# A ring of expert weights and four units beside it: the units given to expert 12 in place of expert 1

### Which function is being tuned?

```python
def moe(h, lp):
    xt = h.reshape(B * T, D)                                  # 256 x 1024
    logits = (xt @ lp['router_w'] + lp['router_b'])
    top_v, top_i = lax.top_k(logits, TOP_K)                   # 4 of 32
    top_w = jax.nn.softmax(top_v, axis=-1)
    combine = jnp.sum(one_hot(top_i, N_EXPERTS) * top_w[..., None], axis=1)
    out = zeros
    for e in range(N_EXPERTS):
        gu = xt @ lp['expert_w_gu'][e] + lp['expert_b_gu'][e]         # 1024 x 2048
        glu = jnp.minimum(gu[:, :D_FF], SWIGLU_LIMIT)
        lin = jnp.clip(gu[:, D_FF:], -SWIGLU_LIMIT, SWIGLU_LIMIT)
        act = glu * jax.nn.sigmoid(SWIGLU_ALPHA * glu) * (lin + 1.0)
        out = out + combine[:, e:e + 1] * (act @ lp['expert_w_down'][e] + lp['expert_b_down'][e])
    return out
```

### What does the change do?

The units outside the ring hold expert 12. Experts 0 to 11 go through the ring alone, on TensorE in one loop. Behind expert 12 follow `list_mm` and `down_bias` (and VectorE's part of them), which stood behind expert 19, and then a loop for the rest. What is loaded before the mixture has the same size and the same place in the order.

```diff
-MIDDLE = 20
+MIDDLE = 12
...
         def once_half(u, i):
 
-            src = unit_src(1, u)
+            src = unit_src(MIDDLE, u)
...
+        with sp.Fori(1, MIDDLE) as it:
+            expert(it, it)
         for u in range(NU):
-            sp.wait_ge(S("chunk_used"), u + 1)
-            expert_unit(2 if u in ONCE else 1, u)
+            sp.wait_ge(S("chunk_used"), (MIDDLE - 1) * NU + u + 1)
+            expert_unit(MIDDLE + 1 if u in ONCE else MIDDLE, u)
         for u in range(NU - len(ONCE)):
-            sp.wait_ge(S("chunk_used"), NU + u + 1)
-            expert_unit(2, u)
-        with sp.Fori(3, NE - 1) as it:
+            sp.wait_ge(S("chunk_used"), MIDDLE * NU + u + 1)
+            expert_unit(MIDDLE + 1, u)
+        with sp.Fori(MIDDLE + 2, NE - 1) as it:
             expert(it, it)
...
         pe.wait_ge(S("slot1_full"), 16 * (FRONT_USES[1] + 1))
-        expert(0, ahead=0)
-        expert(1, from_once, once_in)
-        with pe.Fori(2, MIDDLE) as it:
-            expert(it)
+        with pe.Fori(0, MIDDLE) as it:
+            expert(it, ahead=0)
+        expert(MIDDLE, from_once, once_in)
 
         list_mm()
         down_bias()
-        with pe.Fori(MIDDLE, NE - 1) as it:
+        with pe.Fori(MIDDLE + 1, NE - 1) as it:
             expert(it)
...
-        with dve.Fori(0, MIDDLE) as it:
+        with dve.Fori(0, MIDDLE + 1) as it:
             expert(it, it, it + 1)
...
-        with dve.Fori(MIDDLE, NE - 1) as it:
+        with dve.Fori(MIDDLE + 1, NE - 1) as it:
             expert(it, it, it + 1)
```

### What does the profiler show before the change?

How to read it: one execution, slowest core, us unless ns; L and a number is a source line. 1 busy time by engine, 2 the same in 40 slices (tenths; PEclk the granted TensorE clock), 3 DMA queues, 4 the chain that set the end, 5 groups by cost and what they waited for, 6 DMA issues and landing times.

```text
span 1267.5 us, 16769 instructions
## 1 busy us (share of the span) xinstructions
PE 1205.0 (95%) x6737; PEld 565.8 (45%) x6737; DVE 381.8 (30%) x839; ACT 195.5 (15%) x364; POOL 35.2 (3%) x78
## 2 busy tenths in 40 slices
PE   5999999999999999999999999999999999999997
PEld 2777789988433333333333333333333333333332
DVE  1676983253422121222211121111212212122112
ACT  2340213201112111111111111111111111111102
POOL 3000210030000000000000000000000000000000
PEclk9999999999999999999999999999999999999999
DMA  9998321397895999999999999999999999999995
GB/s 347 343 323 293 101 71 71 108 372 291 321 429 231 430 430 430 427 427 430 429 430 425 428 430 430 429 426 429 429 430 428 426 429 430 429 429 426 429 429 211
DMA packets 67168, 464.22 MB, mean 366 GB/s; under 512 B 7959, under 2 KB 31150, under 8 KB 42046
## 3 DMA queue, kind: packets, MB, share of 16 engines
q1 hardware_dynamic: 64254, 458.19, 87.9%
q0 software_dynamic: 1504, 4.75, 1.1%
q10 hardware_dynamic: 1376, 0.79, 0.2%
HBM read 462.37 MB, written 1.34 MB: 366 GB/s over the span
## 4 chain that ended last, share of the span: by engine, by line
PE 55%; DMA 42%; DVE 1%; SPq 1%; issue 1%; ACT 0%; DVEq 0%
DMA ring<-in_expert_w_gu 40%; PE bank L1313 21%; PE bank L1361 6%; PE bank L693 4%; PE bank L718 4%; PE bank L1153 2%; PE bank L1213 2%; PE bank L1245 2%; DMA ring<-in_w_mod 2%; PE bank L1374 1%; PE bank L645 1%; PE bank L833 1%; PE bank L1263 1%; PE bank L1034 1%; PE bank L1067 1%
## 5 line engine op out<-in xcount | busy, mean ns | idle before, releaser
L1313 PE MATMUL bank<-ring,gate 128*64 128x512 f32 x2016 | 457.5, 609 | 31.6 <-DMA ring<-in_expert_w_gu 30.8
L1313 PEld LDWEIGHTS bank<-ring,gate 128*64 128x64 f32 x2016 | 143.8, 140 | 341.2 <-issue 290.8
L1361 PE MATMUL bank<-ring,pmT 128*64 128x512 f32 x992 | 219.7, 595 | 3.0
L2161 DVE TENSOR_SCALAR gate<-bank 128x512 f32<-128x512 f32 x32 | 22.1, 692 | 389.4 <-PE bank L1313 389.4
L1361 PEld LDWEIGHTS bank<-ring,pmT 128*64 128x64 f32 x992 | 70.7, 137 | 130.5 <-issue 130.3
L1681 ACT ACTIVATE corr<-gate 128x512 f32<-128x512 f32 x32 | 20.1, 630 | 662.8 <-DVE gate L2161 662.8
L2177 DVE TENSOR_TENSOR kk<-bank,spare 128x512 f32<-128x512 f32 x32 | 22.1, 692 | 229.0 <-PE bank L1361 229.0
L1245 PE MATMUL bank<-bt,vt 128*64 128x512 f32 x264 | 63.3, 599 | 0.2 <-DVE vt L2093 0.2
L693 PE MATMUL bank<-hnT,ring 128*128 128x256 f32 x256 | 55.9, 379 | 0.0
L718 PE MATMUL bank<-hnT,ring 128*128 128x256 f32 x240 | 54.9, 383 | 0.1
L693 PEld LDWEIGHTS bank<-hnT,ring 128*128 128x128 f32 x256 | 48.5, 190 | 6.5
(11 more groups left out here) (380 smaller groups left out, 1005.8 us busy)
## 6 DMA issues: line engine op xcount, KB each, us to landing
ring<-in_expert_w_gu SPq DMA_DIRECT2D x125, 2048.0 KB, 20.6
ring<-in_expert_w_down SPq DMA_DIRECT2D x62, 2048.0 KB, 21.6
ring<-in_w_mod SPq DMA_DIRECT2D x24, 1024.0 KB, 11.0
ring<-in_w_in SPq DMA_DIRECT2D x17, 1024.0 KB, 9.8
ring<-in_w_o SPq DMA_DIRECT2D x4, 1024.0 KB, 7.1
more<-in_expert_w_down SPq DMA_DIRECT2D x2, 1024.0 KB, 7.3
ring<-in_w_pool_out SPq DMA_DIRECT2D x2, 1024.0 KB, 6.8
ring<-in_w_rwkv_out SPq DMA_DIRECT2D x2, 1024.0 KB, 13.8
```

What stands on the lines that cost most here:

```text
L1313: last = mm(b[h * SLOTS:(h + 1) * SLOTS, :], xg[:, 2 * (u % 2) + i, u // 2, :], w(u, i, j)[:, h * 512:(h + 1) * 512], start=False, stop=(u ...
L1361: last = mm(DN[h * SLOTS:(h + 1) * SLOTS, :], actT[:, i, u, :], w(GU_UNITS + u, i // 2, i % 2)[:, h * 512:(h + 1) * 512], start=(u == 0 an ...
L2161: v.tensor_scalar(gsb, banks[4][:, :], LIMIT, None, ALU.min).then_inc(S("g_ready"), 1)
```

### What were the times without the change?

| | before |
|---|---|
| time, median of 3 runs | 1268.81 us (1268.28 to 1272.02) |
| profiled execution: time, span | 1269.42 us, 1267.5 us |
| TensorE busy (matmul) | 1205.0 us, 95% of the span |
| gate/up matmuls L1313 | 457.5 us; idle before them 31.6 us, of it 30.8 us until a transfer of `expert_w_gu` |
| down matmuls L1361 | 219.7 us; idle before them 3.0 us |
| moved by DMA | 464.22 MB, mean 366 GB/s |
| chain that ended last, by engine | TensorE 55%, DMA 42% |

### What happened to the run time?

About level: a run takes 0.26% less time than it did.

| | before | after |
|---|---|---|
| time, median of 15 runs each | 1269.8 us (1268.28 to 1274.5) | 1266.36 us (1262.98 to 1270.48) |
| ratio, with its 95% interval | | 0.9974 (0.9962 to 0.9986) |
| profiled execution: time, span | 1269.42 us, 1267.5 us | 1267.22 us, 1264.9 us |
| idle before gate/up matmuls until a transfer | 30.8 us | 28.8 us |

The kernel became faster by about 3.3 us by the ratio (1.8 to 4.8 by the interval; the medians differ by 3.4 us). The forecast was 6.4 us, taken from the 1268.81 us of the first three runs before; from the median of fifteen, 1269.8 us, the forecast time is 7.4 us away. The time lies within the range that was given, but the gain is about half of what was forecast, or less.

What follows compares the result with a forecast made beforehand. Weight transfers were taken as the bound, each queue standstill paid at the end: 1268.8 us less the 14.7 us hole at expert 1 plus a new 8.3 us hole behind expert 12 gives 1262.4 us, 8 times in 10 within 1259 to 1268.

Steps and rivals of the forecast that it cites:

- transfers set the pace: From about expert 8 on, six units of 2 MB take 29.40 us per expert, against 27.16 us of TensorE work.
- the end stays bound by transfers: The stock from the new hole is used up some five experts later, so transfers still bound the end.
- the hole beside expert 1: Queue standstill between 370 and 560 us while expert 1 frees no ring slot; 14.7 us, removed by the change.
- the hole comes back behind expert 12: The queue stands still again where expert 12 is fed from the outside units; about 8.3 us.
- the size of this new hole: From a full ring at about W + 48 to flowing data at W + 56.3, about 8.3 us.
- The start of expert 13: Expert 13 starts at W + 50.9 us, W being the arrival of expert 11's fourth unit.
- the use of the first unit: Expert 13's first unit is free 3.5 us after its start; data flow some 2 us after that.
- the last data: Ten more units fill the ring until about W + 48 us, W being the arrival of expert 11's fourth unit.
- the start of the sum: The time of the kernel before from which the forecast counted, 1268.8 us.
- The way to slower that was named: Some 1.3 us from freed slot to data exposed at each of the first 12 experts, 15 us, about 1278 us; slower: 0.05.

Runs made afterwards that it cites:

- the kernel with list and bias apart: The changed kernel with list and bias product moved back behind expert 19, outside units still with expert 12; 1260.69 us, ratio 0.9932 to the kernel before.
- the kernel with the split units: Outside units 2 and 3 given to expert 8, 4 and 5 to expert 14, list and bias behind expert 19; 1255.18 us, ratio 0.9883 to the kernel before.

### Why was the prediction right in its mechanism and wrong in its size?

The main cause: the change replaces a 14.7 us hole, a stretch in which the weight queue has no free place to fill and carries nothing, by one of 11.0 us behind expert 12, and saves the difference, 3.7 us. Some 6.7 of the 11.0 us come from the list and the bias product, which now stand right behind the expert that is fed from outside the ring. The kernel measured 3.3 us faster (1269.8 to 1266.36 us, ratio 0.9974 with an interval of 0.9962 to 0.9986). With the four units outside the ring (the outside units) spread over experts 8 and 14 and list and bias behind expert 19, no hole was left and the kernel took 1255.18 us against 1269.68.

- That transfers set the pace, six units of 2 MB in 29.4 us against 27.2 us of TensorE work per expert, held in every profile. The waits stop for the experts behind the outside units and come back (after the change with expert 18), so the end stays bound by transfers.
- That the hole beside expert 1 costs its whole length, 14.7 us, and goes away when expert 1 uses the ring, held. From 370 to 560 us the transfers then run at 410 to 442 GB/s in each slice of 4.75 us.
- That the hole comes back behind expert 12, where the list and the bias product now follow at once, held. With these two moved back behind expert 19 and the outside units left with expert 12, the hole shrank from 11.0 to 4.3 us and the kernel took 1260.69 us; list and bias took 5.7 us there and opened no hole. With list and bias alone moved behind expert 12 and the outside units left with expert 1, the time stayed, 1269.02 against 1269.68 us. So list and bias alone are free, the outside units at expert 12 alone leave 4.3 us, and the meeting of the two costs another 6.7 us of hole (5.7 us by the medians).
- The step that failed is the size of this new hole, 8.3 us in the sum and 11.0 us in the trace. The sum let it end when expert 13 had used its first unit and data flowed again. That came 1.0 us later than forecast. The start of expert 13 was 0.5 us early, but the use of the first unit, put at 3.5 us as a quarter of an undisturbed gate/up stage of 13.88 us, was slower: the stage took 15.37 us, and the next transfer was issued 5.3 us after its start, where it was 3.8 us with list and bias moved away. TensorE had waited 1.2 us for VectorE in the list's part, and its granted clock was 0.72 and then 0.50 behind it. In the kernel before, the gate/up stage right behind the list took 15.00 us against 13.88 elsewhere; the forecast had that row before it, and the sum left it out.
- The hole also began 1.7 us earlier than forecast. Ten units of 4.9 us make 49.0 us; the sum put the last data at about 48 us after the moment at which TensorE saw expert 11's fourth unit as arrived, and by the trace they ended 46.3 us after it. So the data were 2.7 us ahead of what TensorE saw. The Trainium skill, DMA: Bandwidth & Descriptors, section Anatomy of one DMA (it tells of the software queue), puts about 2 us of fixed cost on a transfer and most of it behind the last byte. On this hardware queue a unit issued while the queue was empty landed 7.6 us later (the transfer of 714.57 us in the kernel after), 2.7 us more than its 4.9 us of data, which is of that order; how much of it lies behind the last byte is shown by no run here.
- With 11.0 in place of 8.3 the sum of the prediction would have been 1268.8 - 14.7 + 11.0 = 1265.1 us, a gain of 3.7 us, which lies in the measured interval of 1.8 to 4.8 us. Of the 1.3 us that are left to 1266.36 us, 1.0 is the start of the sum: three runs before gave 1268.81 us, fifteen gave 1269.8.
- The way to slower that was named, a free place's delay of 1.3 us exposed at each of the first 12 experts, didn't occur: with the ring alone feeding experts 0 to 11 the transfers stayed at 428 to 430 GB/s from 380 to 700 us.
- What the sum didn't have at all: the last expert's 24 matmuls behind the last wait took 5.37 us in the profiled execution before and 7.07 us after, at granted clocks of 1.00 and of 0.73 to 0.50. Of the profiles of the three other kernels one had 5.37 us there and two had 7.07. How often each occurs in executions without a profile wasn't measured, so whether it moved the median stays open.

### What carries over to other kernels?

Where transfers set the pace, look for slices in which the queue carries nothing: here their length was added to the end, with TensorE busy for 95% of the span. A stock beside the ring should be used in portions smaller than the work that the queue has ahead of it at that point; here two units of 4.9 us at a time left no gap and four, 19.6 us, did. How much the queue had ahead is an estimate of some 18 us: in the kernel after, the last transfer issued before expert 12's start at 677.6 us landed at 698.1 us, and the data are 2.7 us ahead of that. And work that holds up the consumer belongs where the queue is deep, not right behind a stretch in which the consumer freed nothing.

### What did the runs show of the hardware?

In all five profiles a wait of TensorE as short as 1.2 us, between the small matmuls of the list and the bias matmuls, was followed by a granted clock of 0.50, the level of 1.2 GHz. It did not come at the same point each time: in the kernel with list and bias apart the eight bias matmuls took 3.26 us, with 0.50 from 898 us on, and in the kernel after 2.15 us, with the drop only near their end, each behind the same wait. That the wait brings the drop about was not tested by a run without it. The Trainium skill, TensorE: Matmul & The Clock Gate, section What's actually happening, names two levels, 1.2 and 2.4 GHz, and says that the point of the change between them varies from run to run. The rows agree on the levels, 0.50 and 1.00 of full speed. They show the variation from expert to expert within one execution: the same 24 matmuls behind waits of at most 2.1 us took 5.37 to 5.39 us in some experts and 7.07 to 7.09 us in others.

The queue from HBM held 428 GB/s over 825 us without a break in the kernel with the split units. The Trainium skill, DMA: Bandwidth & Descriptors, section Where 436 GB/s comes from, puts the limit of HBM at about 358 GB/s for each core, half of what two cores share, and says that it binds between HBM and SBUF. On this kernel's one core it did not bind, by the 428 GB/s measured; how much is left with a second core at work is shown by no run here.
